# VectorE's last four low weight parts wait for GpSimd in a decoder trunk with 16 routed experts

## The chip, the cores and the metric

The kernel runs on one core of a Trainium2 chip. The metric is device microseconds of one execution. TensorE (PE in the profile) multiplies matrices, VectorE (DVE) and ScalarE (ACT) work on elements, GpSimd (POOL) works on elements and issues the transfers that go by a list of row numbers, and SyncE (SP) issues the plain transfers. Engines meet only at semaphores: an instruction waits until a counter has reached a value.

## The reference

One layer on 1024 rows of 1024 f32 numbers, in two halves. The mixer projects the rows, runs three token mixers beside each other and projects their output; then a layer norm. The second half is a mixture of experts: a router gives each row two of 16 experts and two gates, and

```
for e in range(N_EXPERTS):
    hid = jax.nn.silu(xt @ w_gate[e]) * (xt @ w_up[e])
    out = out + combine[:, e:e + 1] * (hid @ w_down[e])
```

with `w_gate[e]` and `w_up[e]` of 1024x512 and `w_down[e]` of 512x1024, then a second layer norm of `alpha * x + out`. The change lies in the loop over the experts.

## The kernel before, in words

**Tiles.** Each expert gets only the rows that were routed to it, in tiles of 128 rows. With this input there are 24 tiles for 16 experts. The tiles run in one sequence with a running number `g`; each engine has its own copy of the loop (`each_tile`, L480). `last_tile` marks the last tile of an expert, `more` says that another expert follows, so the branch `last_tile and more` is taken 15 times.

**Split numbers.** Every f32 operand of a product is held as a high part (`fp32r`) and a low part, the rest. A product is three passes: high by high, low by high, high by low. So each weight piece of 128x1024 is turned into two parts: ScalarE makes the high part (`expert_hi`, L757, instruction at L762), then VectorE the low part, piece minus high part (`expert_lo`, L764, instruction at L766). An expert has 12 pieces, "units": 0 to 3 are `w_gate`, 4 to 7 `w_up`, 8 to 11 `w_down`. They exist once in the staging buffer (`arena`) and once in split form (`split_weights`), so they are overwritten in a rolling way: a high part may be made when TensorE has used the old piece for the last time, a low part when the high part is there, and SyncE loads the same piece of the expert after that (L521 to L525) when its low part has been made (`xw_lo`).

**A tile on TensorE** (`body`, L667): 24 products for the gate (L673), 48 half-width ones for up in two halves `a` of the hidden columns (L684), and 24 for down (L699). Between the products of the second up half it turns the first half of the hidden values (`transpose_hidden(g, 0)`, L664), which VectorE must have multiplied (`hidden(g, 0)`, L978, instruction L982); then it turns the next tile's rows (L657) and the second hidden half.

**A tile on VectorE** (`body`, L989), in this order: hidden 0, low part 0, low part of hidden 0, hidden 1, low part 1, low part of hidden 1, low parts 2 and 3, low part of the next tile's rows (L965), low parts 4 to 11. An engine works strictly in order, so hidden 0 of the next tile stands behind low part 11.

**A tile on ScalarE** (L790): among its high parts it evicts the down product, scaled by the gates, into `ys` (L816), and signals `y_sb`; high parts 8 to 11 follow.

**A tile on GpSimd** (L602), in this order: gather the rows of tile `g + 2` (L569, once TensorE has turned those of `g + 1`), copy the row numbers of the sums (L584), wait for `ys`, issue the addition of its 128 rows into `acc_dram` by row number (`add_rows`, L587), copy the row numbers for the gates of the next tile into `tok_gate` (L576, which raises `gate_idx_ready` to `g + 2`), and gather those gates (L578). On the very last tile it prepares a bias part (L593), waits for the last addition to land and raises `acc_done` (L600), upon which SyncE loads all eight sum tiles (L530) for the last layer norm.

`wait_apart(eng, signal, count)` (L424) is a wait followed by an increment of an unused semaphore on the same engine: two instructions of their own, behind which the engine's later instructions stand.

Of the kernel before, what the change touches and what calls it, by code (L numbers as in the profile page):

```python
# [40 lines left out]
NE = 16  # L41
# [11 lines left out]
UNITS = 12  # L53
# [79 lines left out]
def hybrid_kernel(nc, x, w_in, b_in, mlstm_norm_w, gmlp_norm_w, gmlp_norm_b, gmlp_ws, gmlp_bs,  # L133
# [3 lines left out]
    with ctx:  # L137
# [3 lines left out]
        def sem(name):  # L141
            return ctx.enter_context(nc.semaphore(name))
# [203 lines left out]
        def by_rows(v):  # L346
# [55 lines left out]
        xw_hi, xw_lo, xw_used = sem("expert_hi"), sem("expert_lo"), sem("expert_units_used")  # L402
# [6 lines left out]
        gates_ready, gates_out, gate_idx_ready, gate_in, sum_index_ready, out_idx_ready, acc_done = (  # L409
            sem(n) for n in ("gates_ready", "gates_stored", "gate_tokens_ready", "gates_gathered", "sum_index_ready",  # L410
                             "tile_sums_ready", "sums_complete"))
# [12 lines left out]
        def wait_apart(eng, signal, count):  # L424


            eng.wait_ge(signal, count)
            eng.sem_inc(waits_passed, 1)
# [81 lines left out]
        def load_unit(sp, e, u):  # L510
            sp.dma_start(unit_slot(u), unit_source(e, u)).then_inc(st_full[u], 16)

        def sp_experts(sp):
            sp.wait_ge(lg_ps, PRIMED + T)
            sp.wait_ge(x1_out, PRIMED + 32 * T)
            for u in range(8, UNITS):
                load_unit(sp, 0, u)
            sp.wait_ge(gates_ready, 1)
            sp.dma_start(gate_dram[P:P + SEQ, :].rearrange("(t p) e -> p t e", p=P), rt[:, 2]).then_inc(gates_out, 16)
            sp.wait_ge(xe_in, 16)  # L520
            with sp.Fori(1, NE) as i:  # L521
                e = sp.snap(i, min_val=1, max_val=NE - 1)
                for u in range(UNITS):
                    sp.wait_ge(xw_lo, UNITS * (e - 1) + u + 1)
                    load_unit(sp, e, u)  # L525

            sp.wait_ge(xw_lo, UNITS * NE)
            sp.wait_ge(acc_done, 1)
            for t in range(T):
                sp.dma_start(final(t), acc_dram[P + t * P:P + (t + 1) * P, :]).then_inc(st_full[t], 16)  # L530
            for t in range(T):
                sp.wait_ge(out_ready, t + 1)
                sp.dma_start(out_tiles[t], final(t)).then_inc(stored, 16)
            sp.wait_ge(stored, 16 * T)


        def final(t):

            return arena[:, t * D:(t + 1) * D]
# [314 lines left out]
        def dve_experts(dve, own):  # L854
# [105 lines left out]
            def split_lo(e, u):  # L960
                expert_lo(dve, e, u, e * UNITS + u + 1)

            def rows_lo(j):
                dve.wait_ge(xe_hi, j + 1)
                dve.tensor_tensor(XR[:, 1], psum[:, 4:6, :].rearrange("p a (k n) -> p (a k) n", n=P), XR[:, 0].bitcast(F32),  # L965
                                  ALU.subtract).then_inc(xe_lo, 1)
# [5 lines left out]
            def one_hot(ts):  # L972

                for t in ts:
                    last = dve.tensor_scalar(hot_rows[:, t, :], i_lo, float(P * (t + 1)), row_of, ALU.add, ALU.is_equal)
                return last

            def hidden(g, a):  # L978
                half = slice(a * DH2, (a + 1) * DH2)
                dve.wait_ge(up_ps, 2 * g + a + 1)  # L980
                dve.wait_ge(sil_sb, g + 1)
                dve.tensor_tensor(hid[:, half], sil[:, half], bank(up_bank[a])[:, 0:DH2], ALU.mult).then_inc(hid_sb, 1)  # L982

            def hidden_lo(g, a):
                dve.wait_ge(hr_hi, 2 * g + a + 1)
                dve.tensor_tensor(HR[:, 1, 2 * a:2 * a + 2], bank(hidT_bank[a])[:, 0:DH2].rearrange("p (f n) -> p f n", f=2),
                                  HR[:, 0, 2 * a:2 * a + 2].bitcast(F32), ALU.subtract).then_inc(hr_lo, 1)

            def body(e, g, last_tile, more):  # L989
                def split(*units):  # L990
                    if last_tile and more:
                        for u in units:
                            split_lo(e + 1, u)

                hidden(g, 0)
                if last_tile and not more:
                    dve.wait_ge(bias_parts, 2)
                    wait_apart(dve, gate_idx_ready, g + 1)
                    own.link(dve.tensor_copy(row_of, tok_gate))
                    one_hot(range(T // 2))  # L1000
                split(0)
                hidden_lo(g, 0)
                hidden(g, 1)
                split(1)
                hidden_lo(g, 1)
                split(2, 3)
                if last_tile and not more:
                    one_hot(range(T // 2, T)).then_inc(bias_parts, 1)
                    return
                rows_lo(g + 1)  # L1010
                split(4, 5, 6, 7, 8, 9, 10, 11)

            total = each_tile(dve, tile_counts(dve, "dve"), body, own)

            def statistics(rows, st, mv):
# [64 lines left out]
        def _(sp):  # L1080
# [99 lines left out]
            load_wout(range(6, KC))  # L1180
            chunk_steps(sp, step)
            sp_experts(sp)


# [944 lines left out]
```

## Time and profile before

| | us |
|---|---|
| median of 3 executions | 952.62 (951.54 to 952.92) |
| profiled execution, span from its first to its last instruction | 950.0 |
| PE busy in it | 925.5 (97%) |
| DVE, ACT, POOL busy | 633.3, 459.2, 208.8 |

The only time given for the profiled execution itself is its span; it is 2.6 us below the median of the executions timed. The span leaves out what lies before the first and after the last instruction.

How to read the profile: a busy PE is one whose matmuls follow on each other. The chain of waits is the work that ended last, followed back from the last instruction. A row of the timeline gives the start and the length in us, the engine, the line, the operation with what it writes and reads, the number of instructions merged, and in brackets how long the engine was idle just before and who released it. Instructions on one engine may overlap by some hundredths of a microsecond.

### The profile page before, as it was taken

The numbers are of one execution on the slowest core, as the hardware profiler recorded it, in microseconds if no ns is written. First come the engines' busy times: TensorE is split into PE (matmuls) and PEld (weight loads), VectorE is DVE, ScalarE is ACT, GpSimd is POOL, SyncE is SP. The second block draws the span as 40 slices with busy tenths as digits, with TensorE's granted clock in tenths as the row PEclk, the third lists the DMA queues.
The fourth block names the chain that finished last, engine by engine and source line by source line (L and its number), as shares of the span: only waits on it lengthen the run. The fifth ranks groups of instructions, "written<-read, shape, count | busy, mean of one in ns | idle before, by whom it ended". The sixth has DMA issues, their size and how long they took to land.

```text
span 950.0 us, 15583 instructions
## 1 busy us (share of the span) xinstructions
PE 925.5 (97%) x5174; PEld 799.9 (84%) x5174; DVE 633.3 (67%) x965; ACT 459.2 (48%) x631; POOL 208.8 (22%) x229
## 2 busy tenths in 40 slices
PE   8999999999999999999889999999999999999997
PEld 8998887888777788888678898898898898898884
DVE  3433599896328877677874389486689983517487
ACT  4532101010348634532515479476788974536653
POOL 3100000010121000000021543524353642324230
PEclk9999999999999999999999999999999999999997
DMA  8620304111563544445386889879699998838264
GB/s 286 205 96 29 100 33 144 45 45 56 197 216 111 203 157 176 163 156 199 137 308 178 267 285 372 309 252 389 183 372 390 390 390 247 290 67 302 75 223 177
DMA packets 72965, 195.20 MB, mean 205 GB/s; under 512 B 9582, under 2 KB 23488, under 8 KB 72928
## 3 DMA queue, kind: packets, MB, share of 16 engines
q1 hardware_dynamic: 60976, 156.43, 45.0%
q0 software_dynamic: 11808, 38.15, 14.5%
q8 instruction: 22, 0.36, 0.2%
q10 hardware_dynamic: 144, 0.14, 0.1%
q14 instruction: 15, 0.12, 0.0%
HBM read 159.47 MB, written 35.22 MB: 205 GB/s over the span
## 4 chain that ended last, share of the span: by engine, by line
PE 90%; DVE 4%; issue 2%; ACT 2%; DMA 1%; POOL 1%; SPq 0%; POOLq 0%; DVEq 0%; ACTq 0%
PE banks L1294 14%; PE banks L684 14%; PE banks L673 13%; PE banks L699 13%; PE banks L1291 9%; PE banks L1434 9%; PE banks L1358 4%; PE banks L657 2%; PE banks L1466 1%; PE banks L664 1%; PE banks L732 1%; DVE split_weights L1885 1%; PE banks L1412 1%; PE banks L1409 1%; DMA arena<-sum_scratch 1%
## 5 line engine op out<-in xcount | busy, mean ns | idle before, releaser
L766 DVE TENSOR_TENSOR split_weights<-arena,split_weights 128x1024 fp32r<-128x1024 f32 x192 | 223.2, 1219 | 0.0
L762 ACT ACTIVATE split_weights<-arena 128x1024 fp32r<-128x1024 f32 x192 | 190.9, 1056 | 3.8 <-DMA arena<-in_w_down 2.0
L684 PE MATMUL banks<-split_weights,split_rows 128*128 128x256 f32 x1152 | 147.5, 284 | 0.0
L684 PEld LDWEIGHTS banks<-split_weights,split_rows 128*128 128x128 f32 x1152 | 142.7, 191 | 1.9
L1294 PE MATMUL banks<-split_weights 128*128 128x512 f32 (+2 forms) x768 | 136.3, 338 | 1.7 <-DVE split_weights L1742 1.6
L699 PE MATMUL banks<-split_weights,split_hidden 128*128 128x512 f32 x576 | 137.5, 394 | 0.0
L673 PE MATMUL banks<-split_weights,split_rows 128*128 128x512 f32 x576 | 136.2, 393 | 0.7 <-DVE split_rows L949 0.7
L1294 PEld LDWEIGHTS banks<-split_weights 128*128 128x128 f32 x768 | 118.7, 189 | 17.6 <-DVE split_weights L1736 2.1
L673 PEld LDWEIGHTS banks<-split_weights,split_rows 128*128 128x128 f32 x576 | 109.2, 190 | 23.6 <-issue 0.8
L699 PEld LDWEIGHTS banks<-split_weights,split_hidden 128*128 128x128 f32 x576 | 106.5, 188 | 21.6
L587 POOL DMA_INDIRECT sum_scratch<-work,tile_sums x23 | 85.0, 3694 | 110.7 <-ACT work L816 101.8
L982 DVE TENSOR_TENSOR work<-work,banks 128x256 f32<-128x256 f32 x48 | 20.2, 422 | 113.4 <-PE banks L684 113.4
L1553 ACT ACTIVATE split_weights<-arena 128x1024 fp32r<-128x1024 f32 (+2 forms) x28 | 25.6, 936 | 136.9 <-PE banks L1294 83.0
L1291 PE MATMUL banks<-split_weights 128*128 128x512 f32 x384 | 87.5, 390 | 0.0
L1291 PEld LDWEIGHTS banks<-split_weights 128*128 128x128 f32 x384 | 71.9, 188 | 15.0
L1827 DVE SCALAR_TENSOR_TENSOR arena<-arena,small 128x1024 f32<-128x1024 f32 x60 | 74.2, 1278 | 0.4
L788 ACT ACTIVATE split_hidden<-banks 128x256 fp32r<-128x256 f32 x48 | 18.5, 385 | 85.9 <-PE banks L664 85.9
L1434 PE MATMUL banks<-split_weights,split_rows 128*128 128x512 f32 x192 | 49.4, 407 | 2.3 <-DVE split_weights L1885 1.3
L569 POOL DMA_INDIRECT work<-x_scratch,tile_tokens x24 | 25.3, 1054 | 103.2 <-PE banks L657 79.0
L1434 PE MATMUL banks<-split_weights 128*128 128x512 f32 x192 | 47.3, 400 | 0.0
L1358 PE MATMUL banks<-split_weights 128*128 128x512 f32 x192 | 46.1, 395 | 0.0
L1434 PEld LDWEIGHTS banks<-split_weights,split_rows 128*128 128x128 f32 x192 | 35.8, 194 | 11.4 <-DVE split_weights L1885 3.4
(349 smaller groups left out, 1117.0 us busy)
## 6 DMA issues: line engine op xcount, KB each, us to landing
arena<-in_w_gate SPq DMA_DIRECT2D x64, 512.0 KB, 7.2
arena<-in_w_up SPq DMA_DIRECT2D x64, 512.0 KB, 7.1
arena<-in_w_down SPq DMA_DIRECT2D x64, 512.0 KB, 10.0
arena<-in_w_in SPq DMA_DIRECT2D x20, 512.0 KB, 5.3
arena<-in_x SPq DMA_DIRECT2D x16, 512.0 KB, 6.8
arena<-in_w_out SPq DMA_DIRECT2D x8, 512.0 KB, 5.0
x_scratch<-arena SPq DMA_DIRECT2D x8, 512.0 KB, 3.5
sum_scratch<-arena SPq DMA_DIRECT2D x8, 512.0 KB, 4.5
```

What stands on the lines that cost most here:

```text
L587: pool.indirect_dma_start(out=acc_dram, out_offset=bass.IndirectOffsetOnAxis(ap=tok_out, axis=0), in_=ys, in_offset=None, compute_op=ALU.a ...
L673: last = pe.matmul(bank(0), XR[:, hx, k, :], wg[:, hw, k, :], start=(k == 0 and i == 0), stop=(k == KC - 1 and i == 2))
L684: last = pe.matmul(bank(up_bank[a])[:, 0:DH2], XR[:, hx, k, :], wu[:, hw, k, a * DH2:(a + 1) * DH2], start=(k == 0 and i == 0), stop=(k == ...
L699: last = pe.matmul(bank(2 + half), HR[:, hx, f, :], wd[:, hw, f, half * 512:half * 512 + 512], start=(f == 0 and i == 0), stop=(f == FC - ...
L762: act.activation(unit_split(u, 0), unit_slot(u), AF.Copy).then_inc(xw_hi, 1)
L766: dve.tensor_tensor(unit_split(u, 1), unit_slot(u), unit_split(u, 0).bitcast(F32), ALU.subtract).then_inc(xw_lo, 1)
L1291: last = pe.matmul(b, wc[:, hw, k, f * P:(f + 1) * P], xT[:, hx, k, half * 512:half * 512 + 512], start=(k == 0 and i == 0), stop=(k == KC ...
L1294: last = pe.matmul(b[:, 0:width], xT[:, hx, k, j * P:(j + 1) * P], wc[:, hw, k, 0:width], start=(k == 0 and i == 0), stop=(k == KC - 1 and ...
L1358: last = pe.matmul(bank(O_BANK[j]), xT[:, hx, k, j * P:(j + 1) * P], wc[:, hw, k, 0:MLW], start=(k == 0 and i == 0), stop=(k == KC - 1 and ...
L1434: last = pe.matmul(bank(6 + half), XRb[ch.b][:, hx, k, :], wo[:, hw, k, half * 512:half * 512 + 512], start=(k == 0 and i == 0), stop=(k = ...
L1553: act.activation(wc[:, 0, 2 * u:2 * u + 2, 0:width], staged_unit(n)[:, 0:2 * width].rearrange("p (k n) -> p k n", k=2), AF.Copy).then_inc( ...
L1827: last = dve.scalar_tensor_tensor(acc[:, f, :], cpad[:, f, i:i + SEQ], convw[:, f, i:i + 1], acc[:, f, :], ALU.mult, ALU.add)
```

## The change

Between low parts 7 and 8 of the next expert, VectorE waits until `gate_idx_ready` has reached `g + 2`, that is until GpSimd has issued the addition of tile `g` and copied the next gate row numbers. SyncE's wait behind its loop over the experts asks for the low parts 0 to 7 of the last expert, no longer for all 12; it is followed by a wait for `acc_done`, as before.

```diff
@@ -524,7 +524,7 @@
                     sp.wait_ge(xw_lo, UNITS * (e - 1) + u + 1)
                     load_unit(sp, e, u)
 
-            sp.wait_ge(xw_lo, UNITS * NE)
+            sp.wait_ge(xw_lo, UNITS * (NE - 1) + 8)
             sp.wait_ge(acc_done, 1)
@@ -1008,7 +1008,10 @@
                     one_hot(range(T // 2, T)).then_inc(bias_parts, 1)
                     return
                 rows_lo(g + 1)
-                split(4, 5, 6, 7, 8, 9, 10, 11)
+                split(4, 5, 6, 7)
+                if last_tile and more:
+                    wait_apart(dve, gate_idx_ready, g + 2)
+                split(8, 9, 10, 11)
```

## Rows read from the trace of the kernel before

**Rows 1.** The page: span, and shares of the chain that ended last.
```profile
span 950.0 us, 15583 instructions
...
PE 90%; DVE 4%; issue 2%; ACT 2%; DMA 1%; POOL 1%; SPq 0%; POOLq 0%; DVEq 0%; ACTq 0%
```

**Rows 2.** The chain of waits (start, length, what) over one tile and into the next.
```profile
700.97 5.44 PE banks L673 x24
...
710.72 0.24 PE banks L664 x2
...
719.01 5.44 PE banks L673 x24
```

**Rows 3.** VectorE's waits, 500 to 905 us: total, times, longest.
```profile
DVE work L982 <- PE banks L684: 111.4, 44, 11.3
```

**Rows 4.** The timeline of one expert's last tile, the next one's beginning, and later.
```profile
717.72 9.17 DVE L766 TENSOR_TENSOR split_weights<-arena,split_weights 128x1024 fp32r<-128x1024 f32 x8
...
719.49 1.11 ACT L816 ACTIVATE work<-banks,small 128x1024 f32<-128x1024 f32 x1
...
721.45 2.40 POOL L587 DMA_INDIRECT sum_scratch<-work,tile_sums  x1 [5.87 <-ACT work L816]
723.25 1.39 POOL L576 COPY tile_gates<-token_index 128x1 int32 x1
723.51 3.90 SPq L511 DMA_DIRECT2D arena<-in_w_down  x4
...
727.45 0.42 DVE L982 TENSOR_TENSOR work<-work,banks 128x256 f32<-128x256 f32 x1 [0.57 <-PE banks L684]
...
728.50 0.32 PEld L664 LDWEIGHTS banks<-ident,work 128*128 128x128 f32 x2
...
738.52 3.90 ACT L762 ACTIVATE split_weights<-arena 128x1024 fp32r<-128x1024 f32 x4
739.49 6.93 POOL L587 DMA_INDIRECT sum_scratch<-work,tile_sums  x1 [5.87 <-ACT work L816]
```

**Rows 5.** The timeline of VectorE and GpSimd around two other additions.
```profile
519.28 9.17 DVE L766 TENSOR_TENSOR split_weights<-arena,split_weights 128x1024 fp32r<-128x1024 f32 x8
```
```profile
523.01 6.94 POOL L587 DMA_INDIRECT sum_scratch<-work,tile_sums  x1 [5.87 <-ACT work L816]
529.36 0.79 POOL L576 COPY tile_gates<-token_index 128x1 int32 x1
...
540.87 1.61 POOL L587 DMA_INDIRECT sum_scratch<-work,tile_sums  x1 [3.15 <-ACT work L816]
541.92 0.77 POOL L576 COPY tile_gates<-token_index 128x1 int32 x1
```

**Rows 6.** The timeline near the end: how fast a waiting engine goes on.
```profile
910.86 0.42 DVE L982 TENSOR_TENSOR work<-work,banks 128x256 f32<-128x256 f32 x1 [0.32 <-PE banks L684]
911.34 0.31 PEld L664 LDWEIGHTS banks<-ident,work 128*128 128x128 f32 x2 [0.72 <-DVE work L982]
...
915.45 0.21 DVE L1019 BATCH_NORM_AGGREGATE small<-small 128x2 f32<-128x12 f32 x1 [0.15 <-DVE small L1017]
```

**Rows 7.** Weight loads: window (PE, PEld, DVE, ACT, POOL, PEclk, DMA, GB/s), landings, ScalarE.
```profile
712.00:730.00 18.00, 18.00 (x110) 16.09 (x109) 16.44 (x17) 15.89 (x19) 6.13 (x6) 1.00 1.03 384
```
```profile
DMA to landing us min/median/max: 6.9/11.1/15.6
```
```profile
774.60 4.28 ACT L762 ACTIVATE split_weights<-arena 128x1024 fp32r<-128x1024 f32 x4
```

**Rows 8.** The timeline from the last addition to the load of the sums.
```profile
901.83 2.40 POOL L587 DMA_INDIRECT sum_scratch<-work,tile_sums  x1 [5.86 <-ACT work L816]
...
905.58 1.05 ACT L802 ACTIVATE split_weights<-work 1x1024 fp32r<-1x1024 f32 x1
...
907.05 2.48 POOL L593 TENSOR_TENSOR split_weights<-work,split_weights 1x1024 fp32r<-1x1024 f32 x1
...
910.72 3.83 SPq L530 DMA_DIRECT2D arena<-sum_scratch  x8
```

## The prediction, made before the changed kernel was run

> **What bounds the kernel now.** I read the page first: TensorE holds 90% of the chain that ended last [rows 1]. Then the chain of waits over the experts: it is TensorE alone, tile after tile, each 719.01 - 700.97 = 18.04 us long with no gap [rows 2]. So between 500 and 905 us nothing that another engine does costs time, and nothing that another engine saves gives any back: a change there can only add a stall, or act behind the last tile. VectorE's waits say the same from its side: before hidden 0 and hidden 1 it waited for TensorE every time, 44 of 44 [rows 3]. The question is therefore how much lead VectorE has, and how much of it the new wait eats.
>
> **The lead.** In the tile shown, the eight low parts 4 to 11 take 9.17 us from 717.72, so 1.146 us each: part 7 ends at 717.72 + 4 x 1.146 = 722.30, part 11 at 726.89. Then VectorE is idle for 0.57 us until TensorE's first up half is done, and hidden 0 runs 727.45 to 727.87. TensorE turns it at 728.50 [rows 4]. Where TensorE did wait for that product, it started 911.34 - (910.86 + 0.42) = 0.06 us after it [rows 6]. So the lead is 0.57 us before hidden 0 and 728.50 - 727.87 - 0.06 = 0.57 us behind it, 1.1 us together, and it is the same in each of the 15 places.
>
> **When the new wait ends.** It ends when the copy of the gate row numbers is done, which stands on GpSimd behind the issue of the addition, which waits for ScalarE's eviction (719.49 + 1.11 = 720.60). The addition starts at 721.45, 0.85 us before part 7 ends [rows 4]. Its length has three kinds. With VectorE idle it takes 1.61 us and the copy ends 541.92 + 0.77 - 540.87 = 1.82 us after its start [rows 5]; eight of the 23 are so. Beside the low parts it takes about 2.40 us (seven) or 6.93 us (eight) [rows 4, 5]. In the long kind the copy ends 529.36 + 0.79 - 528.45 = 1.70 us after the eighth low part has ended (519.28 + 9.17 = 528.45) [rows 5]: the addition was held until VectorE paused. In the 2.40 kind the copy began 1.80 us after the addition's start, against 1.05 us undisturbed, so it was held 0.75 us, until 722.33, which is the boundary at the end of part 7 [rows 4, 5].
>
> The Trainium skill ("SBUF — State Buffer", section "SBUF: two separate sides") says that a VectorE operation with two SBUF inputs and GpSimd share a port pair, held for one whole instruction by whoever came first. By it an addition would be held for one low part at most, 1.15 us; the rows of 6.93 us say that GpSimd can miss the boundaries too. By that rule the long kind would not exist, and the "faster" case below would have no chance at all; the sum would stay.
>
> With the change VectorE is silent from 722.30 on. By the long kind the copy then ends at 722.30 + 1.70 = 724.00; by an addition that is not held at all, at 721.45 + 1.82 = 723.27; by the row as it stands, 723.25 + 1.39 = 724.64. I take 724.00, since both disturbed kinds lead to a start at the boundary. VectorE goes on 0.15 us later, which is what a wait of the same form cost at L1019 [rows 6]; I add 0.05 us, an estimate for the count that the next low part works out behind the wait: 724.20 (bounds 723.42 and 724.84).
>
> **The stall.** Four low parts end at 724.20 + 4.58 = 728.78, hidden 0 at 729.20, and TensorE turns it at 729.26 instead of 728.50: 0.76 us. The bounds give 723.42 + 4.58 + 0.42 + 0.06 - 728.50 = 0 and 1.40 us. All that follows on VectorE (low part 0, the low part of hidden 0, hidden 1, which waits for TensorE's now later products) moves with TensorE; hidden 1 had 0.58 us idle before it as well and needs no second stall. The next eviction, addition and low parts all move by the same 0.76 us, so the wait costs the same again for each expert and doesn't grow.
>
> The wait is met 15 times. Behind the fifteenth only TensorE's last tile is late, and the end hangs on GpSimd there (below): 14 x 0.76 = 10.6 us.
>
> **What else moves.** SyncE issues the loads of `w_down` for the expert after next 1.9 us later (723.51 becomes 725.4), and its queue behind them by nothing, as those wait for low part 0. The piece is wanted at 738.52, now 739.3: 13.9 us instead of 15.0, where landings took 6.9 to 15.6 us [rows 4, 7]. The engines of the transfers were busy all through that stretch at 384 GB/s, and ScalarE had waited 4.28 - 3.90 = 0.4 us for a piece once, in the fifth expert of one tile in a row [rows 4, 7]. A late issue into a full queue loses no throughput, and each tile becomes 0.76 us longer, which gives the loads more time. Nothing, with a bound of 0.4 to 1 us for each of five experts. SyncE's last wait is free: the wait for `acc_done` behind it ends later. ScalarE's high parts don't depend on VectorE. GpSimd is done earlier, which hides.
>
> **The tail.** After tile 22, GpSimd's addition starts at 901.83, the bias part at 907.05, and the sums are loaded from 910.72 [rows 8]. With the wait the gate copy is done 0.6 us earlier; the bias part then waits for ScalarE's part, 905.58 + 1.05 = 906.63, and starts 0.4 us earlier. But now VectorE's low parts run beside it until about 909.2, where they had ended at 907.3. If it is held like a long addition it ends at 911, 1.5 to 2 us later than 909.53; if it slips in at a boundary, 0.4 us earlier. I take +0.4 us.
>
> Sum: 10.6 + 0.4 = 11.0 us on the profiled span of 950.0, so 961.0. The timed executions had a median 2.6 us above that span; I add the 11.0 to the median: **963.6 us**.
>
> **The rivals.**
> *The lead covers it.* If the addition is not held in its first 0.85 us, or comes out like the undisturbed one, VectorE goes on at 723.42 and TensorE never waits: 952.2 to 953 with the tail. For it: the bound is reached exactly, with no margin against me. Against it: fifteen of fifteen additions beside low parts were held.
> *Faster.* The gain must come from the tail, as TensorE has no gap to give. Mechanism: in the executions timed, the last addition is of the 6.93 kind and delays the loads of the sums by 6.93 - 2.40 = 4.5 us; the wait removes it. With no stalls this gives 952.6 - 4.5 = 948.1; with my stalls, 952.6 + 10.6 - 4.5 = 958.7. So it decides only when VectorE goes on before 723.44 + 4.5 / 14 = 723.76. For it: kinds change from expert to expert at the same offset. Against it: it needs both the low bound and a tail other than the one profiled.
> *Dearer.* The copy keeps its 1.39 us or the semaphore takes longer (VectorE on at 724.84): 14 x 1.40 = 19.6, with the tail 972.6. Late loads on top of my forecast, 5 x 0.7 = 3.5 us, give 967.
> *The wait does nothing.* If `gate_idx_ready` were ahead by one, it would be met on arrival. The first copy raises it to 1 and each tile by one, so it is `g + 2` only behind the addition of tile `g`. No chance of note.
>
> **How the numbers follow.** My forecast, a stall of 0.3 to 1.1 us for each expert, 0.73; dearer 0.12; cover holds 0.10; faster 0.05. A measurement of this kernel tells about 0.2% from no change, 1.9 us. Slower is 0.85, within 0.1, faster 0.05. The range leaves out the lowest cases and the end of the dearest: 956 to 971.
>
> **What would show it.** In the changed trace: VectorE idle about 1.9 us between low parts 7 and 8, released by the copy L576; the additions beside low parts all near 2.4 us and none of 6.9; the copy near 0.8; hidden 0 starting straight behind low part 11; TensorE idle about 0.76 us before L664 fifteen times; tiles that follow a new expert's low parts 18.8 us long, the nine others 18.04 us. If TensorE shows no idle time before L664, the lead held and I am wrong. If idle time stands before other lines, such as ScalarE waiting for `w_down`, the loads were the price.

## The result, and the profile after

| | before | after |
|---|---|---|
| median (lowest to highest), us | 952.08 (950.76 to 952.92), 4 runs | 964.53 (962.11 to 968.67), 4 runs |
| ratio | | 1.0122, 95% interval 1.0093 to 1.0151 |
| profiled execution: time, span | not given, 950.0 | 962.11, 960.4 |
| first eviction (L816) of a tile to the last | 502.83 to 899.88 = 397.05 | 499.74 to 907.92 = 408.18 |
| last eviction to the end | 50.12 | 52.48 |

The kernel is 12.4 us slower by the medians, and 10.4 us by the two profiled spans. The spans divide at the evictions: 11.1 us were lost between the first and the last eviction, in the 14 tiles behind the first 14 waits, and 2.4 us behind the last one; 3.1 us were gained ahead of the first, where nothing was changed. Part of that gain is the granted clock of TensorE in the mixer. Windows of the two traces show it (columns as in [rows 7]); from 340 to 360 us, before and then after:

```profile
340.00:360.00 20.00, 19.44 (x110) 17.04 (x110) 13.43 (x37) 8.51 (x21) 0.00 (x0) 0.91 0.39 136
```
```profile
340.00:360.00 20.00, 19.09 (x118) 16.83 (x119) 14.37 (x39) 10.16 (x24) 0.00 (x0) 1.00 0.45 152
```

A mean of 0.91 over 20 us is about 3.6 us at the lower level, 1.2 GHz of 2.4, which costs 1.8 us (an estimate from this row); where the other 1.3 us lie was not traced. The whole time differs from execution to execution by as much: the kernel before, run again beside the experiments, spread from 948.2 to 958.3 us. So for single mechanisms the tile lengths below are the measure, not the whole time. The length of a tile at the same place repeats to 0.02 us from trace to trace (0.11 us in the last two tiles where the loop is unrolled, with the same sum).

The first view to read is the summary of waits after the change, 500 to 920 us: TensorE's, then VectorE's (what waited, for whom: total, times, longest).

```profile
PE banks L664 <- DVE work L982: 10.2, 15, 2.7
```
```profile
DVE work L982 <- PE banks L684: 103.3, 30, 11.3
DVE split_weights L766 <- POOL tile_gates L576: 28.9, 15, 1.9
```

VectorE waits 15 times for the copy, 28.9 / 15 = 1.93 us each, and in those 15 places it no longer waits for TensorE: TensorE waits for it. (The view counts 30 waits of hidden values; the kernel before has 44 up to 905 us [rows 3], and one more in the stretch that answers to the end of this window.) One such place in the timeline, answering to [rows 4]:

```profile
720.98 4.62 DVE L766 TENSOR_TENSOR split_weights<-arena,split_weights 128x1024 fp32r<-128x1024 f32 x4
...
722.75 1.11 ACT L816 ACTIVATE work<-banks,small 128x1024 f32<-128x1024 f32 x1
...
724.70 2.39 POOL L587 DMA_INDIRECT sum_scratch<-work,tile_sums  x1 [5.87 <-ACT work L816]
726.50 0.80 POOL L576 COPY tile_gates<-token_index 128x1 int32 x1
...
727.53 4.63 DVE L766 TENSOR_TENSOR split_weights<-arena,split_weights 128x1024 fp32r<-128x1024 f32 x4 [1.94 <-POOL tile_gates L576]
...
728.78 3.90 SPq L511 DMA_DIRECT2D arena<-in_w_down  x4
...
732.08 0.41 DVE L982 TENSOR_TENSOR work<-work,banks 128x256 f32<-128x256 f32 x1
...
732.55 0.32 PEld L664 LDWEIGHTS banks<-ident,work 128*128 128x128 f32 x2 [0.76 <-DVE work L982]
```

Hidden 0 (L982) has no idle time before it any more, and TensorE's load of it (PEld) has 0.76 us. The row of the product itself, at the same start, gives 0.55 us, as the profile models when the product before it ended; the two are readings of one stall. The tile from one eviction to the next is 18.84 us (722.75 to 741.59), against 18.04.

The 15 additions beside low parts now last 2.13 to 2.41 us; none is of the 6.9 us kind. GpSimd's busy time fell from 208.8 to 168.2 us, and nothing came of it.

The end is where the trace differs from what I wrote. Behind the fifteenth wait:

```profile
909.86 2.40 POOL L587 DMA_INDIRECT sum_scratch<-work,tile_sums  x1 [5.85 <-ACT work L816]
...
912.70 6.83 DVE L766 TENSOR_TENSOR split_weights<-arena,split_weights 128x1024 fp32r<-128x1024 f32 x4 [1.93 <-POOL tile_gates L576]
...
914.83 2.48 POOL L593 TENSOR_TENSOR split_weights<-work,split_weights 1x1024 fp32r<-1x1024 f32 x1
917.27 1.17 POOL L595 COPY tile_sums<-sum_index 128x1 int32 x1
...
919.49 3.81 SPq L530 DMA_DIRECT2D arena<-sum_scratch  x8
...
919.92 0.70 PE L664 MATMUL banks<-ident,work 128*128 128x128 f32 x2 [2.73 <-DVE work L982]
```

Four low parts took 6.83 us, not 4.63: GpSimd's bias part, begun among them, held VectorE by 2.2 us, and TensorE idled 2.73 us. GpSimd's own path to the loads of the sums became only 0.7 us longer (9.63 us from the addition's start, against 8.89 [rows 8]), as the copy behind the bias part took 1.17 us in place of 0.18. TensorE's granted clock was 1.00 in the six microseconds up to the end of its wait, and then fell; this window of the trace after begins there:

```profile
919.90:923.90 4.00, 3.47 (x15) 3.18 (x16) 1.80 (x7) 0.38 (x1) 0.70 (x1) 0.57 0.83 308
```

In the kernel before the same stretch, 909 to 912 us, had the clock at 1.00. The idle time and the lower level together put the end of TensorE's expert products 4.3 us later behind the last eviction: 923.95 + 5.71 - 907.92 = 21.74 us against 911.60 + 5.73 - 899.88 = 17.45 (by the rows of L699). With that the path to the end changed. The chain that ended last (start, length, what) went over the loads of the sums before:

```profile
912.06 8.33 DMA arena<-sum_scratch
```

and goes over TensorE's products after the change:

```profile
919.92 0.70 PE banks L664 x2
...
924.20 5.47 PE banks L699 x24
```

### The profile page after: what moved, and what is told of

Same layout as the page of the kernel before. It is cut to its first block, busy times and chain, and to the rows that moved or that the text cites. A ratio compares the mean times of both kernels' runs of the same rounds, so it can differ in the third digit from the quotient of the medians.

```text
span 960.4 us, 15598 instructions
## 1 busy us (share of the span) xinstructions
PE 927.6 (97%) x5174; PEld 799.1 (83%) x5174; DVE 633.2 (66%) x965; ACT 459.0 (48%) x631; POOL 168.2 (18%) x229
## 4 chain that ended last, share of the span: by engine, by line
PE 68%; ACT 9%; DVE 9%; issue 8%; POOL 4%; DVEq 2%; ACTq 1%; POOLq 0%
PE banks L1297 14%; PE banks L1294 9%; PE banks L1437 8%; PE banks L684 8%; PE banks L673 5%; ACT split_weights L762 5%; PE banks L699 5%; PE banks L1361 4%; POOL sum_scratch L587 4%; DVE split_weights L766 3%; PE banks L657 2%; ACT work L816 2%; PE banks L664 2%; ACT split_rows L780 2%; PE banks L1469 1%
## 5 line engine op out<-in xcount | busy, mean ns | idle before, releaser
L766 DVE TENSOR_TENSOR split_weights<-arena,split_weights 128x1024 fp32r<-128x1024 f32 x192 | 226.6, 1229 | 28.9 <-POOL tile_gates L576 28.9
L762 ACT ACTIVATE split_weights<-arena 128x1024 fp32r<-128x1024 f32 x192 | 190.6, 1055 | 3.6 <-DMA arena<-in_w_down 1.9
L699 PE MATMUL banks<-split_weights,split_hidden 128*128 128x512 f32 x576 | 137.4, 394 | 0.0
L699 PEld LDWEIGHTS banks<-split_weights,split_hidden 128*128 128x128 f32 x576 | 106.6, 188 | 21.5
L982 DVE TENSOR_TENSOR work<-work,banks 128x256 f32<-128x256 f32 x48 | 20.1, 418 | 106.2 <-PE banks L684 106.2
L587 POOL DMA_INDIRECT sum_scratch<-work,tile_sums x23 | 48.6, 2114 | 135.7 <-ACT work L816 123.4
L1437 PEld LDWEIGHTS banks<-split_weights,split_rows 128*128 128x128 f32 x192 | 35.0, 189 | 11.1 <-DVE split_weights L1888 3.4
```

Of the source, the lines that this page charges most:

```text
L587: pool.indirect_dma_start(out=acc_dram, out_offset=bass.IndirectOffsetOnAxis(ap=tok_out, axis=0), in_=ys, in_offset=None, compute_op=ALU.a ...
L699: last = pe.matmul(bank(2 + half), HR[:, hx, f, :], wd[:, hw, f, half * 512:half * 512 + 512], start=(f == 0 and i == 0), stop=(f == FC - ...
L762: act.activation(unit_split(u, 0), unit_slot(u), AF.Copy).then_inc(xw_hi, 1)
L766: dve.tensor_tensor(unit_split(u, 1), unit_slot(u), unit_split(u, 0).bitcast(F32), ALU.subtract).then_inc(xw_lo, 1)
L1437: last = pe.matmul(bank(6 + half), XRb[ch.b][:, hx, k, :], wo[:, hw, k, half * 512:half * 512 + 512], start=(k == 0 and i == 0), stop=(k = ...
```

## The experiments

All times are medians; the ratios are to the kernel before on the same chip. My theory: VectorE is silent until the copy behind the addition is done, and only that silence costs. The rivals: the instructions of the wait or the changed code cost; the loads of the weights, issued later, cost; the end costs nothing of its own.

**The wait, met on arrival (met_wait).**

```diff
-                    wait_apart(dve, gate_idx_ready, g + 2)
+                    wait_apart(dve, gate_idx_ready, g + 1)
```

> The same wait in the same place, but for a count that GpSimd has reached a tile earlier (g + 1), so it is met on arrival. My theory (the cost is VectorE's silence until the copy behind the addition): no idle time before low part 8, tiles of 18.04 us throughout, the time of the kernel before, within 1 us. Rival (the two added instructions or the two pieces of code cost): part of the 0.80 us a tile stays, above 955 us. The long additions of 6.9 us come back, about half of the 15 beside low parts.

954.20 us against 954.13, ratio 1.0005 (0.9982 to 1.0027). All tiles are as long as before, and ten of the 15 additions were long again (6.68 to 6.95 us). Right: the form of the wait is free. Which addition is long differs from trace to trace: the last one was 2.40 us in the kernel before and is 6.94 us here, with the same work around it.

**The wait two parts later (late_wait).**

```diff
-                split(4, 5, 6, 7)
+                split(4, 5, 6, 7, 8, 9)
                 if last_tile and more:
                     wait_apart(dve, gate_idx_ready, g + 2)
-                split(8, 9, 10, 11)
+                split(10, 11)
```

> The wait stands between low parts 9 and 10. My theory (an addition that misses the boundary is held until VectorE falls silent; then silence lasts 1.9 us wherever it stands): additions that slip in early (2.4 us) have their copy done at about the time that part 9 ends, so that VectorE idles about 0.3 us and TensorE not at all; additions that are held to the end of part 9 last 2.40 + 2.29 = 4.7 us, VectorE idles 1.9 us and TensorE 0.76 us, as in the changed kernel. So tiles of two kinds, 18.04 and 18.8 us; with 8 of 15 held, 6 us plus the tail, 960 us; with none held, 954 us. Rival (a held addition is held for a fixed time, not until VectorE pauses): additions of 6.9 us stay and VectorE idles over 4 us, 970 us and more.

962.78 us against 954.13, 1.0092 (1.0053 to 1.0131). The trace shows both kinds side by side. An addition that slipped in at the boundary between parts 7 and 8:

```profile
517.43 6.89 DVE L766 TENSOR_TENSOR split_weights<-arena,split_weights 128x1024 fp32r<-128x1024 f32 x6
...
521.14 2.41 POOL L587 DMA_INDIRECT sum_scratch<-work,tile_sums  x1 [5.86 <-ACT work L816]
522.97 1.38 POOL L576 COPY tile_gates<-token_index 128x1 int32 x1
...
524.58 2.36 DVE L766 TENSOR_TENSOR split_weights<-arena,split_weights 128x1024 fp32r<-128x1024 f32 x2 [0.26 <-POOL tile_gates L576]
```

and one that missed it:

```profile
572.33 6.89 DVE L766 TENSOR_TENSOR split_weights<-arena,split_weights 128x1024 fp32r<-128x1024 f32 x6
...
576.05 4.66 POOL L587 DMA_INDIRECT sum_scratch<-work,tile_sums  x1 [4.73 <-ACT work L816]
...
580.12 0.79 POOL L576 COPY tile_gates<-token_index 128x1 int32 x1
...
581.14 2.36 DVE L766 TENSOR_TENSOR split_weights<-arena,split_weights 128x1024 fp32r<-128x1024 f32 x2 [1.92 <-POOL tile_gates L576]
```

The held addition is held until VectorE stops (572.33 + 6.89 = 579.22), the copy ends 1.69 us after that, and VectorE is silent for 1.92 us, the same as two parts earlier. The silence of 0.26 us costs TensorE nothing: the two tiles behind slipped-in additions are 17.86 us, as before, and the 12 others are 0.8 us longer. This is the lead at work. Only two of 15 slipped in, where I had counted on about seven, so the stalls cost 12 x 0.8 = 9.5 us of tiles in place of the 6 expected.

**The wait two parts earlier (early_wait):** `split(4, 5)`, the wait, `split(6, 7, 8, 9, 10, 11)`.

> The wait stands between low parts 5 and 6, so VectorE is silent before the addition begins. My theory: the addition takes 1.61 us and its copy ends 1.82 us after its start, for all 15; VectorE idles 3.4 us, goes on 0.1 to 0.2 us after the copy, and six low parts behind it make TensorE idle 2.3 us: tiles of 20.4 us, 14 x 2.3 = 33 us plus the tail, 986 to 989 us. Rival (loads of weights are the price, as they are issued later): ScalarE waits for arena pieces and tiles are of many lengths.

995.15 us against 954.13, 1.0452 (1.0391 to 1.0512): 41 us instead of 33 and the tail. All additions took 1.61 to 1.66 us, as expected with VectorE silent. (The profile puts VectorE's silence down to a high part of ScalarE, but part 6 starts 0.23 us after the copy's end, 524.02 against 523.00 + 0.79, as behind the wait of the change.) Of the 14 tiles, nine were 2.3 to 2.6 us longer than before, as expected. The five others were 3.7 to 3.9 us longer, at a lower clock of TensorE, 0.92 over the tile in each of the five and 1.00 in each of the nine. Here is a tile without a wait, and the next one, inside which TensorE idled 2.0 us before L664 (until 708.94):

```profile
679.45:697.65 18.20, 18.20 (x110) 16.29 (x109) 9.04 (x11) 12.13 (x14) 4.47 (x6) 1.00 0.52 120
697.65:719.54 21.89, 19.88 (x109) 17.75 (x109) 16.37 (x18) 15.95 (x20) 5.21 (x6) 0.92 0.99 346
```

Up to 708.94 the clock was 1.00; in the 4 us behind it, 0.62. So an idle time of 2.0 us sometimes brings a stretch at the lower level behind it, which costs 1.5 us more. After the change's 0.55 us (both by the rows of the products) the clock stayed at 1.00 over the experts. The loads are not the price: ScalarE's high parts (L762) waited for pieces of `w_down` for 1.9 us in four waits over the whole kernel, in this kernel and in the changed one alike, and for 2.0 us in four in the kernel before. The view of line L762 has this in both (for what it waited: total, times):

```profile
  DMA arena<-in_w_down: 1.9, 4
```

In the two profiled spans the kernel is 42.7 us longer, and 39.9 us of it lie in these 14 tiles.

**Only the first 14 waits (all_but_last), and only the fifteenth (last_only).** The loop over the experts is unrolled by one, so that `more` tells the fifteenth place.

```diff
-            with eng.Fori(0, NE - 1) as i:
-                expert(eng.snap(i, min_val=0, max_val=NE - 2), True)
+            with eng.Fori(0, NE - 2) as i:
+                expert(eng.snap(i, min_val=0, max_val=NE - 3), 1)
+            expert(NE - 2, 2)
...
-                if last_tile and more:
+                if last_tile and more == 1:
```

(`more == 2` for the second of them.) Both, and the last version below, also hold the change's edit of SyncE's wait, which is tried alone further down.

> The wait is kept in the first 14 places and left out in the fifteenth; the loop over the experts is unrolled by one on every engine for that. Theory: each wait costs 0.80 us of TensorE's time and the fifteenth cost 2.4 us at the end, since there GpSimd's bias part (2.48 us) and a low part held each other. Expected 14 x 0.80 = 11.2 us over the kernel before, 963.3 us, all low parts in one unbroken run before the last tile. Rival (the end costs the same without the wait): no difference to the changed kernel.

> Only the fifteenth wait is kept, in the same unrolled loop. Theory: no tile longer than 18.04 us before it, the low part beside GpSimd's bias part held 2.2 us, TensorE idle 2.7 us before L664, and 2.0 to 2.5 us over the kernel before: 954.4 us. Rival (the fifteenth wait is hidden in the tail): 952.1 us.

The first 14 alone: 964.72 us against 952.81, 1.0120 (1.0094 to 1.0145), so the whole loss of the change within the interval; its tiles are 408.18 us from first to last eviction, as in the changed kernel. The fifteenth alone: 951.48 us, 0.9990 (0.9974 to 1.0006), no loss, where I expected 2 us. Its trace has the held low parts as foreseen (6.85 us, TensorE idle 2.67 us), and 52.38 us from the last eviction to the end.

```profile
902.42 6.85 DVE L767 TENSOR_TENSOR split_weights<-arena,split_weights 128x1024 fp32r<-128x1024 f32 x4 [1.85 <-POOL tile_gates L577]
```

What I had missed is what it is compared with: that stretch is 50.1 us in the profiled execution before, with a short last addition, but 52.3 to 52.9 us in the three executions profiled in which the last addition was long and the order behind it unchanged (met_wait, all_but_last, sp_edit_only). So the wait trades one cost for the other. How often the last addition is long in the executions that were only timed, no trace shows.

**The bias part behind acc_done, in the changed kernel (change_bias_last) and in the kernel before (before_bias_last).**

```diff
             def gather_sums(g):
-                pool.wait_ge(bias_parts, 2)
-                pool.tensor_tensor(bias_r[:, 1, :], ln2[0:1, 1, :], ...).then_inc(bias_parts, 1)
                 wait_apart(pool, y_out, ADDED + 16 * g)
...
                 pool.sem_inc(acc_done, 1)
+                pool.wait_ge(bias_parts, 2)
+                pool.tensor_tensor(bias_r[:, 1, :], ln2[0:1, 1, :], ...).then_inc(bias_parts, 1)
```

> The changed kernel, with GpSimd's bias part (L593) moved behind the raising of acc_done, so that it holds up neither the low parts nor the loads of the sums. Theory: the four low parts before the last tile take 4.6 us again instead of 6.8, the sums are loaded 2 us earlier or more after the last addition's start (9.6 us before), bounded by that addition's landing, and the whole is 2 to 4 us faster than the changed kernel: 960.5 to 962.5 us. Rival (the low part was held by the gather of the gates, not by the bias part): still 6.8 us.

> The kernel before with the same move. Theory: there the sums were loaded 0.9 us after the bias part had ended; without it the landing of the last addition decides, 6.8 us or more after its start at 901.83, so the loads start 1 to 2 us earlier and the whole is 1 to 2 us faster: 950.6 us. Rival (the bias part is then late for TensorE, which needs it before the last layer norm): no gain.

In the changed kernel: 962.42 us, 1.0093 (1.0063 to 1.0124) to the kernel before. That overlaps the interval of the change itself (1.0093 to 1.0151), so the gain is read from the profile and not from the times. The four low parts take 4.63 us again, with the bias part out of their way:

```profile
914.96 4.63 DVE L766 TENSOR_TENSOR split_weights<-arena,split_weights 128x1024 fp32r<-128x1024 f32 x4 [1.93 <-POOL tile_gates L576]
915.52 1.56 POOL L578 DMA_INDIRECT small<-gate_scratch,tile_gates  x1 [0.78 <-POOL tile_gates L576]
...
919.42 0.22 POOL L593 COPY tile_sums<-sum_index 128x1 int32 x1 [2.35 <-DMA sum_scratch<-work,tile_sums]
```

and last eviction to end is 49.22 us instead of 52.48. The gather of the gates still stands beside them, so it was the bias part that held them. But the sums are loaded 8.9 us after the last addition's start (912.13 to 921.02) in place of 9.6: the landing decides then, and the 2 us expected there were 0.7.

In the kernel before: 953.92 us against 952.81, 1.0009 (0.9993 to 1.0025), nothing gained. In the profiled execution the last addition was long, and GpSimd waited 2.74 us for its landing with the bias part already out of the way. The stretch to the end took 55.8 us, with the clock at 0.57 from 930 to 940 us, against 0.88 in met_wait. The rival that I had named shows too: TensorE waited 0.94 us for the bias part, now late.

```profile
917.15 1.05 PE L720 MATMUL banks<-split_weights 128*128 128x2 f32 x8 [0.94 <-POOL split_weights L600]
```

With a long addition the move has nothing to win; whether it wins with a short one no trace here shows.

**SyncE's edit alone (sp_edit_only).**

```diff
-            sp.wait_ge(xw_lo, UNITS * NE)
+            sp.wait_ge(xw_lo, UNITS * (NE - 1) + 8)
```

> Only the second edit, SyncE's wait for fewer low parts. My theory: it is followed by a longer wait for acc_done, so no difference, within 1 us of the kernel before. A rival would need the loads of the sums to start earlier after the last eviction than in the kernel before (10.8 us).

952.11 us against 953.25, 0.9987 (0.9968 to 1.0006): free, as it looked.

**A version that beats both (last_wait_bias_last):** the fifteenth wait alone, and the bias part behind `acc_done`.

> The version that the experiments point to: the kernel before with the fifteenth wait alone and the bias part behind acc_done. Theory: the 14 tiles before cost 18.04 us each, the last addition is never of the long kind, and from the last eviction to the end it takes 49.2 us as in the changed kernel with the bias part moved, against 50.1 us with a short last addition and 52.9 us with a long one in unchanged order. Expected 1 to 3 us below the kernel before, 950.5 us. Rival: the end is set by other work, and nothing is gained.

950.14 us against 953.25, ratio 0.9971 (0.9955 to 0.9986), so 3.1 us faster, just beyond the 1 to 3 us that I expected: a gain of 0.3%, small but clear of 1 by its interval. Tiles before the last as in the kernel before; 48.78 us from the last eviction to the end. Its timeline there:

```profile
902.17 2.39 POOL L588 DMA_INDIRECT sum_scratch<-work,tile_sums  x1 [5.86 <-ACT work L817]
903.98 0.79 POOL L577 COPY tile_gates<-token_index 128x1 int32 x1
904.92 4.63 DVE L767 TENSOR_TENSOR split_weights<-arena,split_weights 128x1024 fp32r<-128x1024 f32 x4 [1.85 <-POOL tile_gates L577]
...
910.65 3.73 SPq L531 DMA_DIRECT2D arena<-sum_scratch  x8
```

GpSimd waits for the addition's landing there, 2.23 us before its next copy. Neither half gained by itself (last_only 0.9990, before_bias_last 1.0009, both intervals holding 1); together they did. The wait is worth its silence in the one place where the addition's landing is on the path to the end, and only with the bias part out of the way.

## Why the prediction was right, point by point

- *TensorE has no gap, so nothing can be gained over the experts.* Right. GpSimd's 40 us of shorter additions changed no tile.
- *The copy ends 1.70 us after part 7.* Measured: part 7 ends at 725.60, the copy at 726.50 + 0.80 = 727.30, so 1.70.
- *VectorE goes on 0.20 us later.* 727.53 - 727.30 = 0.23 us.
- *A stall of 0.76 us, each time the same.* TensorE's idle time before L664 was 0.76 us in the row above and the tiles grew by (408.18 - 397.05) / 14 = 0.80 us. Measured from the eviction, the load starts 732.55 - 722.75 = 9.80 us behind it, against 728.50 - 719.49 = 9.01 before [rows 4]: 0.79 us later, so the tile's growth is the stall, and the row's idle time is a little less. The forecast 0.76 was short because VectorE went on 0.07 us later than the 724.20 of the prediction (at 727.53, less the 3.26 us between the two evictions; the 0.05 us in it for what the next low part works out stood on no row; 0.23 us was measured where 0.20 had been put). Sum 11.1 in place of 10.6.
- *The loads cost nothing.* Right, as above.
- *The tail +0.4 us.* Wrong in size and in mechanism: it was +2.4 us in the profiled pair. I had counted 14 waits and not 15 because "the end hangs on GpSimd", and had weighed that VectorE would hold GpSimd's bias part. In fact the bias part held VectorE, by 2.2 us, TensorE's clock fell behind its idle time of 2.73 us, and the end then hung on TensorE. Against executions with a long last addition the same end costs nothing, so a mean over executions should lie between; last_only's 0.9990 fits that. The total could come out right with this wrong because the tail is at most 2.4 of 13.5 us.
- *The rival "faster"* rested on a long last addition in the timed executions. In three traces that end so, the loads of the sums come 4.0 to 4.4 us later behind the last eviction (15.28 us in met_wait, 10.84 before), close to the 4.5, but the end only 2.2 to 2.8 us later. Of the difference 0.8 us is that ScalarE's first row of a loaded tile (L826) comes 7.62 us behind the first load in met_wait, against 8.43; the rest is not traced. It came out as a gain only where the 14 other waits were gone and the bias part was moved.
- *The Trainium skill's port rule* ("SBUF — State Buffer", section "SBUF: two separate sides"): that the holder keeps the pair for the whole instruction is what the bias part shows, one GpSimd instruction of 2.48 us and 2.2 us lost by VectorE beside it. That the loser gets it at that instruction's end does not hold for additions: in late_wait 13 of 15 missed the boundaries between low parts and got in only when VectorE stopped. The measurements show who waited for whom; that it is this port is the page's explanation, and no run here isolates it.

By medians I forecast +11.0 and measured +12.4 us. The mechanisms sum to 11.1 us with a tail that costs nothing and to 13.5 with the profiled pair's, and 12.4 lies between. The interval, 1.0093 to 1.0151, is 9 to 14 us, so the time alone can't tell these apart; the tiles can.

## What to carry to other kernels

Where one engine bounds a loop without a gap, find the lead of each engine that feeds it (idle time before its due instruction, plus the time its result lies ready), and compare a new wait's silence with that number: 1.93 us of silence against 1.1 us of lead cost 0.8 us, 0.26 us cost nothing. Freeing an engine off the path (here GpSimd, 40 us) is worth something only where its product is due, here once, at the end. And before pricing the end of a kernel, look whether its last transfer has two kinds of length: one profile shows only one of them.

## What the runs showed that I had not expected

- An indirect addition issued beside VectorE's two-input operations mostly slips in at the first boundary or waits until VectorE stops: 2.40 or 6.93 us before, 2.41 or 4.66 us with the wait two parts later. Which it is differs between traces at the same relative time (seven of 15 short in the kernel before, five in met_wait). It is not always one or the other. In last_only, this addition got in two boundaries later, while VectorE ran eight low parts in a row from 769.67 to 778.90:

```profile
773.39 4.66 POOL L588 DMA_INDIRECT sum_scratch<-work,tile_sums  x1 [5.87 <-ACT work L817]
```

  A held addition ends 1.49 us behind the moment at which it gets in (576.05 + 4.66 - 579.22 in late_wait), so this one got in at about 776.6 us, where part 9 ends.
- A GpSimd operation on one partition (1x1024) held VectorE's 128-partition operation for 2.2 us.
- The granted clock of TensorE: after idle times of 0.55 us (rows of the products) it stayed at 1.00; after 2.0 us it fell in five tiles of 14 (0.92 over the tile) and stayed in nine.
